# Letting table functions of one set change places in a scheduled decoder kernel

## The chip, the cores and the metric

The kernel runs on the 8 cores of one Trainium2 chip. Each core computes one of the eight batch elements, from the same weights, and the cores don't talk to each other. The metric is the device time of the slowest core in microseconds. A core has a matrix engine (PE, with its weight loads listed apart as PEld), a vector engine (DVE), an activation engine (ACT), GpSimd (POOL) and a queue for transfers (SP). Each engine runs its own list of instructions in the order in which they were written down, and waits on semaphores for the others.

## The reference, cut to what matters

For each batch element, x is a 2048 x 1024 matrix. There are two layers, and each mixer stands between two half-step SwiGLU blocks:

```
h = h + 0.5 * swiglu_ffn(rmsnorm(h), w_in, w_out)            # silu(gate) * up, width 2816
layer 0:  g = gelu_tanh(u @ w_in[:, :R] + b);  xb = conv4(u @ w_in[:, R:] + b)
          gate_x, gate_a = sigmoid(blockdiag(xb) + gate_b)   # four blocks of 256
          log_a = 8 * gate_a * log_sigmoid(lam);  a = exp(log_a)
          h_t = a_t * h_{t-1} + sqrt(1 - a_t^2) * gate_x * xb
          h = h + (h_t * g) @ w_out + b_out
layer 1:  p = softmax(q1 k1^T / 8) - lam * softmax(q2 k2^T / 8)     # causal, 8 heads
          o = rmsnorm(p @ v) per head;  h = h + o @ w_o
output:   rmsnorm(h)
```

The keys and values of layer 1 come from the stream after layer 0.

## The kernel before

Everything is held transposed: the residual stream is a tile of 8 x 128 partitions by 2048 tokens, cut into four blocks of 512 tokens. The stages follow one another: feed-forward, recurrent block (RG-LRU), feed-forward, feed-forward, differential attention, feed-forward. Norms of the next stage are mixed into the end of the one before.

The code first writes all operations down in program order, each with the bytes that it reads and writes, and with a guessed cost and latency. `schedule()` then plays the program through with these guesses, and sets the order of each engine's list anew. Among the first 24 operations of ACT that are still open (96 of PE, 24 of DVE, 16 of POOL, 1 of SP) it takes the one that could start first; starts within 0.12 us count as equal, and then the earlier one in the program wins. An operation is eligible when all that it depends on has been placed. Besides the true dependences there are some made by hand, the `extra` ones: transfers of SP keep their order, so do those of POOL, matmuls that write one PSUM bank keep theirs, and so do ACT's table functions. The true dependences alone decide which semaphores are waited for; the `extra` ones only shape the order. Operations of ACT without a table (Copy, Identity, Square) are free of the last rule.

`TABLE` (line 477) names three sets: "g" holds GELU and tanh, "e" exp and log, "s" SiLU. Where the set changes, the compiler puts an ACT_TABLE_LOAD into ACT's list. `schedule()` counts 1.4 us for it.

Three places matter here.

- **Feed-forward.** Each of 88 units has 16 matmuls and one SiLU, in the order of the matmuls. Norms between them (`norm_ln`, line 563: a log and an exp) change the set twice.
- **Recurrent block** (`emit_rg`). It goes in eight steps of four channel groups. A step first has a run of set "g": four GELUs of the step before (`gb`, line 803) and eight tanhs (`gates`, line 791), between which the fourth group's convolution result is copied to bf16 on ACT (`cast`, line 785). Then comes a run of set "e": four times exp, exp, log, exp (`decay1`, `decay2`). DVE has the convolution (`conv`), a product with the gate (the lambda that `gates` returns), the scan (line 828) and the evictions; POOL the casts and three products.
- **Attention** (`emit_attn`). A step multiplies 128 keys with 512 queries of one head for both maps (`s_stage`, line 1110), takes two exps into bf16 (line 1121), and multiplies with the values of the step (`pv_stage`). The score matmuls use three PSUM banks in turn. PE fills up with the projections of the next pair of heads (`Filler`). When 512 queries of a head are done, an epilogue follows, 32 in all: copies out of PSUM (lines 1146, 1149), reciprocals and scalings on DVE (`epi_1`, `epi_2`), the sum of squares (`epi_3`, the reduction in line 1167), then `epi_4` on ACT, a log and an exp over 128 x 4 numbers, then scalings on DVE (`epi_5`, its instructions carry line 505) and four transposes on PE (`epi_6`, line 488), copied back in line 1184. All exps and logs of the attention, and of the norms at its end, are of set "e", with no other table function between them: 640 large exps and 64 small operations of `epi_4` are one run.

Helpers give most instructions their line: 480 is a matmul, 488 a transpose, 496 an activation, 505 and 508 a tensor_scalar, 513 a scalar_tensor_tensor, 517 a tensor_tensor, 525 a copy, 531 a transfer.

The lines that the steps of the argument touch:

```
1110 def s_stage(i):
...
1121     ACT(pt[:, mp, c0:NB], PS((2 * i + mp) % 3, c0, NB), AF.Exp, scale=0.125)
1170 def epi_4():
1171     ACT(dv("rs4", 0, 4), dv("ss4", 0, 4), AF.Ln, bias=EPS, scale=1.0 / 128.0)
1172     ACT(dv("rs4", 0, 4), dv("rs4", 0, 4), AF.Exp, scale=-0.5)
 799     ACT(pgx, pgx, AF.Tanh, bias=dv("hgb", n * 4 + jj), scale=0.5)
 807     ACT(g, pb, AF.Gelu_apprx_tanh, bias=cv("rg_b_in", ch))
```

Of the kernel before, what the change touches and what calls it, by code (L numbers as in the profile page):

```python
# [118 lines left out]
class Prog:  # L119
# [59 lines left out]
    def schedule(self):  # L179
        everything = sorted((op for e in self.ENGS for op in self.ops[e]), key=lambda o: o.seq)  # L180
        extra = {}
        last = {}
        for op in everything:
            keys = []
            if op.eng == "sp":
                keys.append("sp")
            elif op.dma_sem is not None:
                keys.append("pooldma")
            if op.table is not None:
                keys.append("table")  # L190
            for (ar, lo, hi) in op.banks:
                keys.append(("bank", lo // 2048))
            extra[id(op)] = [last[k] for k in keys if k in last]
            for k in keys:
                last[k] = op
        before = {id(op): {id(o): o for o in op.all + extra[id(op)]} for op in everything}
# [9 lines left out]
        table = None  # L206
# [47 lines left out]
        while seq < total:  # L254
# [7 lines left out]
            key, st, op = pick  # L262
# [3 lines left out]
            if op.table is not None and op.table != table:  # L266
                table = op.table
# [1135 lines left out]
```

How the kernel before makes its waits and increments, by code:

```python
            def run(e, engobj):  # L356
                for op in self.ops[e]:
                    todo = waits[id(op)]
                    if op.fn is None:
                        for key, v in todo:
                            engobj.wait_ge(sems[key], v)
                        continue
                    for key, v in todo[1:]:
                        engobj.wait_ge(sems[key], v)
                    ins = op.fn(engobj)
                    if todo:
                        first = ins[0] if isinstance(ins, list) else ins
                        first.wait_op(sems[todo[0][0]], todo[0][1], "sem-ge")
                    if op.dma_sem is not None:
                        for one in (ins if isinstance(ins, list) else [ins]):
                            one.then_inc(sems[op.dma_sem], 16)
                    elif op.inc:
                        ins.then_inc(sems[e], 1)
```

## Time and profile before

| what | us |
|---|---|
| median of 3 runs | 2929.39 |
| lowest and highest run | 2925.45 and 3268.63 |
| the profiled execution's own time | 2928.01 |
| its span on the slowest core (core 5) | 2926.5 |
| spans of the 8 cores | 2920.4 to 2926.5 |
| busy: PE, DVE, ACT, POOL | 2694.1, 1403.6, 924.3, 415.2 |

The span runs from the first to the last instruction of the core. Busy times are of the slowest core. PE's busy time hides that a matmul takes about twice as long while the granted clock is 0.5. The stages can be found by the windows: the recurrent block from about 540 to 840 us, attention's steps from about 1875 to 2400 us.

### The profile page before, as it was taken

How to read it: one execution, taken by the hardware profiler on the slowest of the kernel's cores; microseconds unless marked ns; L12 is line 12 of the kernel's file. 1: busy time of each engine (PE TensorE's matmuls, PEld its weight loads, DVE VectorE, ACT ScalarE, POOL GpSimd, SP SyncE). 2: the span in 40 equal slices, each digit the busy share in tenths (PEclk: the TensorE clock that was granted, in tenths of full speed). 3: DMA queues.
4: the chain of work that ended last, by engine and by line, in shares of the span. 5: the costliest groups of instructions: out<-in, count | busy, mean ns of one | idle time of the engine just before them, and what ended most of it. 6: DMA issues, size and time to landing. Idle time of an engine off the chain costs nothing.

```text
span 2926.5 us, 33237 instructions; the slowest of 8 cores (2920.4 to 2926.5 us)
## 1 busy us (share of the span) xinstructions
PE 2694.1 (92%) x13792; PEld 1196.1 (41%) x13792; DVE 1403.6 (48%) x2390; ACT 924.3 (32%) x1742; POOL 415.2 (14%) x564
## 2 busy tenths in 40 slices
PE   3999999877799999999999999899988899999997
PEld 1444444232334433443444444355545444444442
DVE  2233333888953234447333345856465443333346
ACT  3110111676651100132011114367767643011113
POOL 1100000045531100000000000122222111000000
PEclk9999999989999999999999999899999999999998
DMA  8517440300035423332433123411114142334213
GB/s 166 55 15 94 44 43 1 44 0 1 8 40 55 43 22 37 37 29 32 49 43 43 18 34 101 116 37 30 23 30 120 62 47 21 41 43 44 24 20 115
DMA packets 230855, 133.56 MB, mean 46 GB/s; under 512 B 187824, under 2 KB 197296, under 8 KB 230576
## 3 DMA queue, kind: packets, MB, share of 16 engines
q0 software_dynamic: 200192, 82.85, 26.1%
q1 hardware_dynamic: 30512, 48.59, 5.3%
q8 instruction: 108, 1.77, 0.2%
q14 instruction: 43, 0.35, 0.0%
HBM read 189.08 MB, written 16.78 MB: 70 GB/s over the span
## 4 chain that ended last, share of the span: by engine, by line
PE 72%; DVE 17%; ACT 5%; DMA 3%; issue 1%; POOL 1%; SPq 0%; DVEq 0%; POOLq 0%; ACTq 0%
PE ps L480 72%; DVE R L513 9%; ACT R L496 4%; DVE R L517 3%; DMA R<-ffn_w_in 2%; DVE R L828 1%; DVE R L505 1%; POOL R L517 1%; DVE R L508 1%; ACT L496 1%; DVE EC L1167 1%; DVE EC L525 1%; DMA R<-diff_w_o 0%; ACT EC L496 0%; DVE R L525 0%
## 5 line engine op out<-in xcount | busy, mean ns | idle before, releaser
L480 PE MATMUL ps<-R 128*128 128x512 bf16 (+3 forms) x13440 | 2656.2, 354 | 180.8 <-ACT R L496 61.1
L480 PEld LDWEIGHTS ps<-R 128*128 128x128 bf16 (+1 forms) x13440 | 1171.3, 98 | 1629.5 <-DVE R L513 281.5
L496 ACT ACTIVATE R<-ps 128x512 bf16<-128x512 f32 (+2 forms) x1020 | 528.4, 557 | 1623.1 <-PE ps L480 1548.2
L517 DVE TENSOR_TENSOR R<-R,ps 128x512 bf16<-128x512 f32 x352 | 241.6, 687 | 808.9 <-PE ps L480 680.5
L513 DVE SCALAR_TENSOR_TENSOR R<-ps,R 128x512 f32<-128x512 f32 x672 | 451.8, 690 | 354.6 <-PE ps L480 345.8
L513 DVE SCALAR_TENSOR_TENSOR R<-R,EC 128x512 bf16<-128x512 f32 (+2 forms) x480 | 307.5, 687 | 69.0 <-ACT R L496 66.5
L531 POOL DMA_DIRECT2D R<-ffn_w_in x88 | 109.4, 1255 | 1488.7 <-PE ps L480 1487.8
L496 ACT ACTIVATE R<-R 128x512 bf16<-128x512 f32 (+1 forms) x300 | 174.6, 622 | 170.6 <-DVE R L513 89.7
L517 POOL TENSOR_TENSOR R<-R,EC 128x128 bf16<-128x128 bf16 x256 | 106.1, 433 | 357.8 <-ACT R L496 354.8
L517 DVE TENSOR_TENSOR R<-ps,R 128x512 f32<-128x512 f32 x160 | 104.2, 684 | 93.5 <-PE ps L480 93.1
L517 POOL TENSOR_TENSOR R<-R 128x512 bf16<-128x512 f32 (+1 forms) x88 | 120.5, 1385 | 65.6 <-ACT R L496 43.7
L480 PE MATMUL ps<-R,EC 128*128 128x512 bf16 x224 | 86.6, 402 | 26.2 <-ACT R L496 23.3
L1149 DVE COPY R<-ps 128x387 f32<-128x387 f32 x64 | 35.8, 559 | 106.2 <-PE ps L480 105.6
L496 ACT ACTIVATE R<-ps,EC 128x512 f32<-128x512 f32 x96 | 64.7, 683 | 57.8 <-PE ps L480 27.6
L505 DVE TENSOR_SCALAR R<-R,EC 128x128 bf16<-128x128 f32 (+2 forms) x264 | 66.8, 311 | 21.7 <-ACT EC L496 13.2
L517 DVE TENSOR_TENSOR R<-R 128x512 bf16<-128x512 f32 (+1 forms) x96 | 65.9, 716 | 9.6 <-DMA R<-R 8.6
L531 POOL DMA_DIRECT2D R<-ffn_w_out x88 | 49.5, 660 | 47.5 <-PE ps L480 47.5
L828 DVE TENSOR_TENSOR_SCAN R<-R,EC 128x512 f32<-128x512 f32 x32 | 49.6, 1549 | 9.5 <-POOL R L517 9.2
L496 ACT ACTIVATE R<-R,EC 128x512 f32<-128x512 f32 x64 | 51.8, 809 | 1.2
L480 PEld LDWEIGHTS ps<-R,EC 128*128 128x128 bf16 x224 | 21.7, 98 | 67.4 <-ACT R L496 46.3
L496 ACT ACT_TABLE_LOAD x35 | 44.9, 1283 | 1.7 <-PEq L396 1.1
L496 ACT ACTIVATE EC<-EC 128x4 f32<-128x4 f32 (+2 forms) x67 | 13.9, 207 | 70.7 <-DVE EC L1167 58.9
(31 smaller groups left out, 269.6 us busy)
## 6 DMA issues: line engine op xcount, KB each, us to landing
R<-ffn_w_in POOLq DMA_DIRECT2D x88, 512.0 KB, 9.2
R<-ffn_w_out POOLq DMA_DIRECT2D x88, 256.0 KB, 12.8
R<-xT SPq DMA_DIRECT2D x4, 2048.0 KB, 26.5
h_spill<-R SPq DMA_DIRECT2D x4, 2048.0 KB, 7.7
R<-R SPq DMA_DIRECT2D x256, 32.0 KB, 1.9
R<-h_spill SPq DMA_DIRECT2D x4, 2048.0 KB, 14.2
outT<-R SPq DMA_DIRECT2D x4, 2048.0 KB, 7.7
R<-rg_w_in POOLq DMA_DIRECT2D x2, 2048.0 KB, 28.2
```

The costliest lines, as they stand in the source:

```text
L480: op = P.add("pe", lambda e: e.matmul(out.ap, lhsT.ap, rhs.ap, start=start, stop=stop, skip_group_check=shared), reads=[lhsT, rhs], writes ...
L496: P.add("act", lambda e: e.activation(out.ap, in_.ap, func, bias=_a(bias), scale=_a(scale)), reads=rd, writes=[out], cost=0.08 + 0.00083 * ...
L505: P.add(eng, lambda e: e.tensor_scalar(out.ap, in0.ap, _a(s1), None, op0), reads=rd, writes=[out], cost=ew(eng, in0))
L508: P.add(eng, lambda e: e.tensor_scalar(out.ap, in0.ap, _a(s1), _a(s2), op0, op1), reads=rd, writes=[out], cost=ew(eng, in0))
L513: P.add(eng, lambda e: e.scalar_tensor_tensor(out.ap, in0.ap, _a(s), in1.ap, op0, op1), reads=rd, writes=[out], cost=ew(eng, in0) + 0.06)
L517: P.add(eng, lambda e: e.tensor_tensor(out.ap, in0.ap, in1.ap, op), reads=[in0, in1], writes=[out], cost=ew(eng, in0))
L525: P.add(eng, lambda e: e.tensor_copy(out.ap, in_.ap), reads=[in_], writes=[out], cost=ew(eng, in_))
L531: return P.add(eng, lambda e: e.dma_start(out=oa, in_=ia), reads=reads, writes=writes, dma=sem, cost=1.2 if eng == "pool" else 0.1, lat=2. ...
L828: P.add("dve", lambda e: e.tensor_tensor_scan(u.ap, a_.ap, u.ap, h0.ap, ALU.mult, ALU.add), reads=[a_, u, h0], writes=[u], cost=1.2)
L1149: P.add("dve", lambda e, src=src, dst=dst: e.tensor_copy(dst.ap.rearrange("p a b -> p (a b)"), src.ap), reads=[src], writes=[dst], cost=0.45)
L1167: P.add("dve", lambda e: e.tensor_reduce(s4.ap, SQF[:, :, :].ap, mybir.AxisListType.X, ALU.add), reads=[SQF[:, :, :]], writes=[s4], cost=0.6)
```

## The change

In `schedule()` the key "table" is gone. Before, each table function depended on the table function just before it in the program, so that ACT had all of them in program order. Now the program's table functions are cut into runs, a run being as many as follow each other with the same set; a table function depends on every one of the run before its own (`run_before`), and on none of its own run. Within a run the planner may place them as it does any other operation. Costs, look-ahead and true dependences stay the same, and so do all instructions; what can differ is the order of the five lists.

```diff
         last = {}
+        run, run_before, run_of = [], [], None
         for op in everything:
...
             if op.table is not None:
-                keys.append("table")
+                if op.table != run_of:
+                    run_before, run, run_of = run, [], op.table
+                run.append(op)
...
             extra[id(op)] = [last[k] for k in keys if k in last]
+            if op.table is not None:
+                extra[id(op)] += run_before
```

## Rows read from the trace of the kernel before

**Rows 1.** The page: busy time by engine, and the chain's shares by engine.

```profile
PE 2694.1 (92%) x13792; PEld 1196.1 (41%) x13792; DVE 1403.6 (48%) x2390; ACT 924.3 (32%) x1742; POOL 415.2 (14%) x564
...
PE 72%; DVE 17%; ACT 5%; DMA 3%; issue 1%; POOL 1%; SPq 0%; DVEq 0%; POOLq 0%; ACTq 0%
```

**Rows 2.** Windows: start:end, length, busy by engine; then PEclk, DMA share, GB/s.

```profile
75.00:540.00 465.00, 458.05 (x2075) 194.01 (x2073) 169.75 (x253) 69.58 (x116) 34.09 (x38) 1.00 0.38 42
540.00:840.00 300.00, 231.06 (x926) 89.49 (x925) 258.05 (x359) 202.91 (x304) 147.16 (x117) 0.91 0.11 13
...
1875.00:2400.00 525.00, 476.51 (x3910) 264.53 (x3911) 297.78 (x753) 350.50 (x821) 117.13 (x271) 0.95 0.23 51
```

**Rows 3.** Waits, 1875:2400: engine, line, whom it waited for; us, times, longest.

```profile
ACT EC L496 <- DVE EC L1167: 58.9, 26, 4.1
...
PE ps L480 <- ACT R L496: 23.7, 17, 3.1
...
DVE R L505 <- ACT EC L496: 13.2, 12, 2.0
PEld ps L488 <- DVE R L505: 13.2, 19, 2.8
...
PE ps L488 <- DVE R L505: 8.6, 7, 2.7
```

**Rows 4.** Timeline of ACT, 2125.5:2133: start, us, line, tiles, count, idle before.

```profile
2126.92 0.45 ACT L496 ACTIVATE R<-ps 128x128 bf16<-128x128 f32 x2 [0.38 <-PE ps L480]
2130.24 0.45 ACT L496 ACTIVATE EC<-EC 128x4 f32<-128x4 f32 x2 [2.88 <-DVE EC L1167]
2130.59 2.04 ACT L496 ACTIVATE R<-ps 128x512 bf16<-128x512 f32 x4
```

**Rows 5.** Timeline of PE, 2123.5:2133.

```profile
2123.16 5.56 PE L480 MATMUL ps<-R 128*128 128x512 bf16 x42
2131.22 0.39 PE L480 MATMUL ps<-R 64*128 64x512 bf16 x1 [2.50 <-ACT R L496]
```

**Rows 6.** Groups of ACT, 1875:2400, shapes apart: count, busy, mean ns, idle before.

```profile
L496 ACT ACTIVATE R<-ps 128x512 bf16<-128x512 f32 x448 | 240.2, 597 | 53.3 <-PE ps L480 51.3
```

**Rows 7.** Windows in attention, without and with an epilogue's stall.

```profile
2093.00:2118.00 25.00, 24.90 (x260) 17.13 (x258) 5.74 (x18) 22.69 (x53) 3.12 (x8) 1.00 0.01 2
2118.00:2143.00 25.00, 20.80 (x163) 10.93 (x161) 17.54 (x46) 13.78 (x37) 7.52 (x19) 0.93 0.16 32
```

**Rows 8.** Window of the recurrent block's six middle steps.

```profile
592.00:814.00 222.00, 173.09 (x708) 68.72 (x708) 200.50 (x265) 147.84 (x224) 121.44 (x94) 0.92 0.03 3
```

**Rows 9.** Waits, 592:814.

```profile
ACT R L496 <- DVE R L513: 31.3, 7, 5.4
...
ACT R L496 <- POOL R L517: 23.2, 7, 4.3
...
DVE R L513 <- ACT ps L496: 8.2, 10, 1.6
...
DVE R L525 <- ACT R L496: 3.8, 4, 1.5
```

**Rows 10.** Timeline of ACT, 688:710: one run of set "g".

```profile
689.86 0.69 ACT L496 ACTIVATE R<-ps,EC 128x512 f32<-128x512 f32 x1
693.59 0.69 ACT L496 ACTIVATE R<-ps,EC 128x512 f32<-128x512 f32 x1 [3.05 <-POOL R L517]
698.67 0.63 ACT L496 ACTIVATE R<-R 128x512 bf16<-128x512 f32 x1 [4.39 <-DVE R L513]
...
707.79 1.28 ACT L496 ACT_TABLE_LOAD   x1
```

**Rows 11.** Timeline of ACT, 573:582: the first step, tanhs without GELUs.

```profile
573.94 1.28 ACT L496 ACT_TABLE_LOAD   x1
...
578.64 1.65 ACT L496 ACTIVATE R<-R,EC 128x512 f32<-128x512 f32 x2
580.31 1.28 ACT L496 ACT_TABLE_LOAD   x1
```

## The prediction

> **What bounds the kernel now.** I read the page first. PE is busy for 2694.1 us and 72% of the chain that ended last is PE [rows 1], so an order on ACT can only pay where PE, or what PE waits for, stands behind ACT. The windows by stage show where PE has room. In a feed-forward stage it is busy 458.05 of 465 us; there is nothing to win. In the recurrent block it is busy 231.06 of 300 us and DVE 258.05, so that DVE is the engine that sets the pace there. In attention PE is busy 476.51 of 525 us, DVE 297.78, ACT 350.50: PE sets the pace, with 48.5 us of gaps [rows 2]. About 2% (58 us) is what a measurement of this kernel can tell from no change.
>
> Then I read the waits of these two stages. In attention one is on ACT and odd: its small 128 x 4 operations waited 26 times, 58.9 us in all, for the reduction of line 1167, and PE waited 17 times, 23.7 us, for ACT's large activations [rows 3]. The timeline shows how the two belong together: ACT stops at 2127.37, sits 2.88 us in front of the small log, and behind it runs four 512-column exps at a stretch, which had all they needed [rows 4]. PE stops at 2128.72 and waits 2.50 us for one of those exps, since its next score matmul needs that PSUM bank [rows 5]. So the old chain of table functions holds exps behind a log that waits for DVE.
>
> In the recurrent block ACT waits 23.2 us for POOL and 31.3 us for DVE's line 513 in six steps [rows 9]. One run of set "g" shows it: the first GELU, 3.05 us of waiting, the second GELU, 4.39 us, the bf16 copy, and the tanhs only after that [rows 10].
>
> **The change part by part.** It adds and removes no instruction; every term below is a wait.
>
> *Feed-forward and norms.* SiLUs come in the order of PE's banks, and a norm's exp depends on its log. In a run of these there is nothing that could overtake, and the borders of runs are kept. Cost nothing. The cover is that PE has next to no idle time there; where a queue moves by a few operations, I allow 2 us either way.
>
> *Attention, the small log.* An exp that is ready may now stand ahead of the log in ACT's list. The planner takes it, since by its rule the earliest start wins, and the log's start lies behind the whole DVE chain of the epilogue. What it can give back is the time that PE waited for ACT, 23.7 us [rows 3]. From below: behind the stall of 2.88 us stood 2.04 us of ready exps [rows 4], so 0.71 of the stall can be filled at once, and 0.71 x 23.7 = 16.8 us. From above: as soon as the exps drain, PE fills the banks again, and the whole 23.7 us goes. I take the middle, 20 us. What is late next: DVE's scalings of `epi_5` already wait 12 times, 13.2 us, for the small exp, and PE's transposes wait for them, 7 times 8.6 us as matmuls and 19 times 13.2 us as weight loads [rows 3]. Those stay, as the reduction isn't earlier.
>
> *Attention, the clock.* In a stretch without a stall the granted clock is 1.00 (2.4 GHz) and PE is busy 24.90 of 25 us. In the stretch after it, with the stall, PE is busy 20.80 us and the clock is 0.93, a mean of 1.2 and 2.4 GHz [rows 7]. Over the stage the mean is 0.95 [rows 2]; 0.05 x 525 = 26 us is what the lower level takes at most. If it goes in the measure in which PE's idle time goes, 20 of 48.5 us, that is 11 us; if the clock falls for other gaps, nothing. Part of the low time is idle anyway, so I take 5 us.
>
> *Recurrent block.* Tanhs may now stand ahead of the waiting GELUs and, so, ahead of the copy. That shortens ACT's run, but DVE is busy 200.50 of 222 us in the six middle steps [rows 8], and its operations aren't fewer. What DVE waited for ACT there is 8.2 + 3.8 = 12.0 us [rows 9]: the end above. For the end below there is a price that this order can add, a table load. In the first step, where the run of set "g" holds no GELU, a load stands in front of the tanhs, then two exps run without a further load, and a load stands only before the log [rows 11]. In the step of rows 10 the load stands before the exps. So the set that is loaded for a leading tanh isn't the one that is loaded for a leading GELU, though the code gives both the letter "g". If a tanh is placed first in a run, the GELU behind it needs a load more, 1.28 us [rows 10], and seven steps have both: 7 x 1.28 = 9.0 us of loss. The first GELU of a step had no wait in the row shown, and wins a tie by its place in the program; so I put this far below one half. Between +12.0 and -9.0 I take 3 us of gain, a little over the middle, as tanhs that fill a wait are what the two largest rows of ACT's waits offer.
>
> The Trainium skill, "ScalarE: Activation LUTs", section "Table sets: the hidden batching unit", says the same of the sets and against this change: tanh is in the set with exp, and one should batch by set, not by function. Rows 11 agree as far as they go. The same page of the Trainium skill, section "What ACT_TABLE_LOAD costs", gives some 2.66 us for a switch with its drain; by that the loss would be 18.6 us instead of 9.0.
>
> *Sum.* 20 + 5 + 3 = 28 us. The profiled execution took 2928.0 us (span 2926.5), 1.4 us under the median of the runs; its 2928.0 - 28 = 2900 is about 2901 on the median's scale, -1.0%.
>
> **The rivals.**
>
> *The wait moves to the transposes (slower).* Place: the end of each epilogue. A log that becomes ready just after two exps were placed ahead of it waits for both, 2 x 240.2/448 = 1.07 us [rows 6], and so do `epi_5` and PE's transposes, which PE meets in its order. 32 epilogues x 1.07 = 34.3 us. With the 20 us gained, no gain on the clock, and 3 us of the recurrent block, that gives 2929.4 + 34.3 - 23 = 2941. It decides from where more than two epilogues in three pass the delay on to PE. For it: 19 of 32 groups of transposes have a wait for DVE already. Against it: the planner takes the log as soon as it is ready, so that on the mean it stands behind one half of an exp rather than two, and many transposes have matmuls of the projections in front of them.
>
> *A tanh leads (smaller gain).* The 9.0 us above instead of the 3 us gained: 2929.4 - 25 + 9 = 2913. For it: the two different loads. Against it: the first GELU is seldom late.
>
> *More comes off.* All 23.7 us of PE's waits, 11 us of clock, 12.0 us in the recurrent block: 2929.4 - 46.7 = 2883. For it: the same reordering serves both stages and DVE's chain would start earlier. Against it: DVE's 90% there, and other gaps of PE in attention.
>
> *The order stays as it was.* If the guessed costs let the log be ready when ACT comes free, the planner's list is the old one: 2929. Against it: 26 stalls of 32 on the chip, of a mean 2.3 us, are more than a wrong guess of some tenths.
>
> **How the numbers follow.** Forecast (2888 to 2918): 0.46. More comes off: 0.19, most of it at 2872 to 2890. A tanh leads: 0.13. Transposes: 0.13, spread from 2925 to 2950 by the share of epilogues. Order unchanged: 0.09. The predicted time is the forecast's, 2901. The range from 2872 to 2940 leaves out about 0.05 below and 0.06 above. Faster by over 2% is under 2871: the far end of the third rival, 0.08. Slower by over 2% is over 2988; only a failure in both stages at once gets there, 0.03. The rest, 0.89, lies within 2%.
>
> **What would show the steps.** In the waits of attention, the row of ACT's small operations for line 1167 falls from 58.9 us to below 20, and PE's for ACT from 23.7 to a few us; a stall that stays should be short. The window of attention shortens by 20 to 30 us, with the clock at 0.96 or more. The rows of transposes waiting for DVE keep their size; if they grow by more than 15 us, the first rival is at work. Table loads stay at two in a step of the recurrent block; three mean a leading tanh. There the ACT timeline shows tanhs in front of the second GELU, and DVE's busy share stays near 90%. The forecast is wrong if PE's waits in attention for DVE or POOL rise by what those for ACT fall, or if the recurrent block moves by more than 12 us.

## The result, and the profile after

The changed kernel is faster by 1.1%: the ratio to the kernel before is 0.989, with a 95% interval from 0.9861 to 0.9918. Its runs lie at 2893.4 to 2896.7 us, the profiled one at 2895.4 us, against 2925 to 2929 us before. In some executions the cores of a die, or a few of them, have a lower granted clock for a time; those runs, and in the experiments below such cores of a profile, are left out. All profiles below are of core 5, with core 1 where it says so.

Where the time went is seen from windows cut at the same places in both kernels. The first line below is attention with what stands around it, from the table load ahead of its norms to the load after it; the second is the last stretch. The columns are start:end, length, busy time of PE, PEld, DVE, ACT and POOL, PEclk, DMA share and GB/s. Before:

```profile
1785.70:2426.10 640.40, 575.69 (x4396) 310.10 (x4393) 379.19 (x888) 391.24 (x898) 118.72 (x274) 0.95 0.26 63
...
2426.10:2926.50 500.40, 472.31 (x2119) 198.51 (x2118) 198.03 (x296) 86.16 (x141) 31.45 (x35) 0.98 0.31 45
```

After:

```profile
1777.80:2391.90 614.10, 573.59 (x4395) 310.55 (x4393) 378.40 (x888) 393.13 (x897) 118.43 (x274) 0.96 0.26 66
...
2391.90:2892.10 500.20, 472.38 (x2119) 198.80 (x2118) 197.97 (x296) 86.19 (x141) 31.44 (x35) 0.98 0.31 45
...
75.00:540.00 465.00, 458.11 (x2077) 194.27 (x2075) 168.95 (x252) 69.60 (x118) 34.09 (x38) 1.00 0.36 42
540.00:840.00 300.00, 237.51 (x961) 92.53 (x961) 266.71 (x373) 207.14 (x307) 153.63 (x117) 0.90 0.12 15
```

Attention is 640.4 - 614.1 = 26.3 us shorter. PE's busy time there falls by 2.1 us only, so 24.2 us are gaps that closed. The last stretch and the first feed-forward stage [rows 2] are the same. What is left of the 34 us between these two cores' spans was gone before attention: the recurrent block does more in the same 300 us (PE 237.5 against 231.1, DVE 266.7 against 258.1 [rows 2]).

Two operations serve as a ruler for both stages: the 32 scans of the recurrent block and the 32 reductions of the epilogues. Each line has the shortest, median and longest duration in ns, then the start of the first and of the last in us. Before and after:

```profile
L828 DVE TENSOR_TENSOR_SCAN R<-R,EC x32: 1270/1280/2304, 586.2 to 832.6; 128x512 f32<-128x512 f32 x32
...
L1167 DVE TENSOR_REDUCE EC<-R x32: 685/686/689, 1887.9 to 2377.1; 128x4 f32<-128x512 f32 x32
```

```profile
L833 DVE TENSOR_TENSOR_SCAN R<-R,EC x32: 1271/1279/2283, 587.0 to 825.6; 128x512 f32<-128x512 f32 x32
...
L1172 DVE TENSOR_REDUCE EC<-R x32: 685/686/687, 1877.9 to 2342.4; 128x4 f32<-128x512 f32 x32
```

The scans took 246.4 us from first to last and take 238.6 now, 7.8 less. The reductions took 489.2 and take 464.5, 24.7 less. Lines are shifted by five in the changed kernel: 496 is 501, 1167 is 1172, 505 is 510, 488 is 493.

The waits of attention (1875 to 2370 us) answer to [rows 3]; the columns are engine and line, whom it waited for, us in all, times, longest:

```profile
ACT EC L501 <- DVE EC L1172: 18.0, 22, 4.3
...
PEld ps L493 <- DVE R L510: 10.0, 17, 1.2
...
DVE R L510 <- ACT EC L501: 8.1, 12, 1.6
...
PE ps L493 <- DVE R L510: 5.4, 9, 0.9
PE ps L485 <- ACT R L501: 2.5, 6, 0.8
```

ACT's wait for the reduction fell from 58.9 to 18.0 us, and PE's wait for ACT from 23.7 to 2.5 us. The longest stall, 4.3 us, is as long as before. The timeline of ACT at the epilogue that [rows 4] showed tells how:

```profile
2104.96 0.45 ACT L501 ACTIVATE R<-ps 128x128 bf16<-128x128 f32 x2 [1.46 <-PE ps L485]
2106.05 2.06 ACT L501 ACTIVATE R<-ps 128x512 bf16<-128x512 f32 x4 [0.64 <-PE ps L485]
2108.41 0.45 ACT L501 ACTIVATE EC<-EC 128x4 f32<-128x4 f32 x2 [0.30 <-DVE EC L1172]
2108.77 1.07 ACT L501 ACTIVATE R<-ps 128x512 bf16<-128x512 f32 x2
```

The four exps that stood behind the small log stand ahead of it now. Not all four were ready at once: the first began 0.64 us after ACT came free, when PE had its scores done. The stall before the log is 0.30 us instead of 2.88, and PE's own gap at this place, in PE's timeline, is 0.85 us instead of 2.50 [rows 5]:

```profile
2101.70 6.85 PE L485 MATMUL ps<-R 128*128 128x512 bf16 x43
2109.40 0.61 PE L485 MATMUL ps<-R 64*128 64x512 bf16 x1 [0.85 <-ACT R L501]
```

In the recurrent block the run of set "g" that answers to [rows 10] has three tanhs between the second GELU and the copy:

```profile
686.23 1.28 ACT L501 ACT_TABLE_LOAD   x1
687.53 0.69 ACT L501 ACTIVATE R<-ps,EC 128x512 f32<-128x512 f32 x1
691.04 0.69 ACT L501 ACTIVATE R<-ps,EC 128x512 f32<-128x512 f32 x1 [2.82 <-POOL R L522]
691.62 0.65 ACT L501 ACTIVATE ps<-ps,EC 128x512 f32<-128x512 f32 x1
692.20 0.69 ACT L501 ACTIVATE R<-ps,EC 128x512 f32<-128x512 f32 x1
692.76 0.67 ACT L501 ACTIVATE ps<-ps,EC 128x512 f32<-128x512 f32 x1
697.12 0.63 ACT L501 ACTIVATE R<-R 128x512 bf16<-128x512 f32 x1 [3.68 <-DVE R L518]
...
704.90 1.28 ACT L501 ACT_TABLE_LOAD   x1
```

From the first GELU to the next load this run takes 17.4 us, against 17.9 us in [rows 10]. The waits for POOL and DVE are still there in this run: nothing fills the first, and the tanhs fill 1.8 us of the second. In four of the seven runs that hold both functions, tanhs stand ahead of the second GELU, too. The first two lines below are such a run (the operation that writes PSUM in place is a tanh, the one that waits for POOL is the second GELU); the last line is the second GELU of the same step before:

```profile
654.97 0.65 ACT L501 ACTIVATE ps<-ps,EC 128x512 f32<-128x512 f32 x1
...
658.87 0.69 ACT L501 ACTIVATE R<-ps,EC 128x512 f32<-128x512 f32 x1 [2.65 <-POOL R L522]
```

```profile
660.80 0.69 ACT L496 ACTIVATE R<-ps,EC 128x512 f32<-128x512 f32 x1 [4.16 <-POOL R L517]
```

### The profile page after: what moved, and what is told of

The parts are those of the page before. It is cut to its first block, busy times and chain, and to the rows that moved or that the text cites. A ratio compares the mean times of both kernels' runs of the same rounds, so it can differ in the third digit from the quotient of the medians.

```text
span 2893.8 us, 33247 instructions; the slowest of 8 cores (2890.3 to 2893.8 us)
## 1 busy us (share of the span) xinstructions
PE 2689.1 (93%) x13792; PEld 1196.8 (41%) x13792; DVE 1403.6 (49%) x2390; ACT 926.9 (32%) x1742; POOL 419.6 (15%) x564
## 4 chain that ended last, share of the span: by engine, by line
PE 74%; DVE 18%; ACT 4%; DMA 2%; issue 1%; POOL 1%; SPq 0%; DVEq 0%; POOLq 0%; ACTq 0%
PE ps L485 74%; DVE R L518 9%; DVE R L522 3%; ACT R L501 3%; DMA R<-ffn_w_in 1%; DVE R L833 1%; DVE R L510 1%; POOL R L522 1%; DVE R L513 1%; DVE EC L530 1%; DVE R L530 0%; DVE R L1154 0%; ACT L501 0%; DVE EC L1172 0%; ACT R L1151 0%
## 5 line engine op out<-in xcount | busy, mean ns | idle before, releaser
L485 PE MATMUL ps<-R 128*128 128x512 bf16 (+4 forms) x13440 | 2651.2, 353 | 155.3 <-DVE R L518 47.4
L501 ACT ACT_TABLE_LOAD x35 | 44.9, 1283 | 1.7 <-PEq L401 1.1
L966 ACT ACTIVATE R<-ps 128x256 bf16<-128x256 f32 x64 | 25.0, 390 | 32.8 <-PE ps L485 28.2
```

The costliest lines, as they stand in the source:

```text
L485: op = P.add("pe", lambda e: e.matmul(out.ap, lhsT.ap, rhs.ap, start=start, stop=stop, skip_group_check=shared), reads=[lhsT, rhs], writes ...
L501: P.add("act", lambda e: e.activation(out.ap, in_.ap, func, bias=_a(bias), scale=_a(scale)), reads=rd, writes=[out], cost=0.08 + 0.00083 * ...
L966: P.add("act", lambda e: e.activation(dst.ap, src.ap.rearrange("p (a b) -> p a b", a=2), AF.Copy), reads=[src], writes=[dst], cost=0.3)
```

## The experiments

The theory was: the small log of the epilogues held exps back that were ready; taking it out of the way is nearly all of attention's gain, and the recurrent block's 7.8 us come from set "g". The rivals: the planner's guess that each chained table function starts 0.1 us late; a chance order somewhere else. Ten kernels were run, each timed against the kernel before. The ruler of scans and reductions gives for each (in us, last start less first start):

| kernel | ratio (interval) | scans | reductions | ACT for the reduction, times |
|---|---|---|---|---|
| before | 1 | 246.4 | 489.2 | 58.9, 26 |
| changed | 0.989 (0.9861 to 0.9918) | 238.6 | 464.5 | 18.0, 22 |
| e1_only_e | 0.9876 (0.9825 to 0.9928) | 243.2 | 463.7 | 17.4, 21 |
| e2_only_g (core 1) | 1.0006 (0.9975 to 1.0038) | 242.3 | 489.1 | 59.0, 26 |
| e3_small_log | 0.9902 (0.9866 to 0.9939) | 246.2 | 466.3 | 20.7, 23 |
| e4_log_border | 0.9964 (0.9934 to 0.9993) | 238.6 | 490.2 | 58.5, 26 |
| e5_no_lat | 0.9987 (0.9977 to 0.9998) | 243.5 | 491.2 | 59.3, 25 |
| e6_tanh_leads | 0.9894 (0.9877 to 0.991) | 241.7 | 462.5 | 18.1, 22 |
| e7_late_log | 0.9948 (0.9934 to 0.9963) | 246.6 | 475.5 | 31.8, 20 |
| e8_costs | 0.9857 (0.9841 to 0.9874) | 245.1 | 467.0 | 12.6, 7 |
| e9_keep_lat | 0.9928 (0.9894 to 0.9962) | 242.6 | 467.9 | 20.5, 23 |
| e10_ffn_costs | 0.9805 (0.979 to 0.982) | 238.6 | 466.5 | 17.8, 21 |

The ratios can't be compared with each other to some tenths of a per cent, since the kernel before itself took 2923 to 2959 us beside e1 to e4, 2924 to 2929 us beside e5 to e8, and 2934 to 2956 us beside e9 and e10. So the ruler decides what a stage did. On it the cores of one kernel agree within 1.2 us for the scans in nine of the twelve kernels and within 3.7 us in the others (e1, e2, e3), and within 7 us for the reductions.

**One set at a time.** e1_only_e frees set "e" and chains the others, e2_only_g frees set "g":

```diff
             if op.table is not None:
                 ...
                 run.append(op)
+                if op.table != "e":        # "g" in e2_only_g
+                    keys.append("table")
```

> Only table functions of set e (exp, log) may change places; those of sets g and s keep the old chain. Theory (the small log of the epilogues held the exps back, and this is most of the gain): attention's steps stay 26 us shorter, the recurrent block is as before or within 3 us of it; about 2903 us, ratio 0.991. Rival (most of the gain comes from the recurrent block, and attention only moves with it): 2920 us or more, ratio 0.997 or above.

> Only table functions of set g (GELU, tanh) may change places; exps and logs keep the old chain. Theory: the recurrent block ends 8 us earlier as in the changed kernel, attention keeps its 26 waits for line 1167 with about 59 us; about 2921 us, ratio 0.997. Rival (the block's gain needs the exps' freedom too, or is a mere shift): 2929 us, ratio 1.000.

Set "e" alone gives all of attention's gain (463.7), and set "g" none of it (489.1). But the recurrent block answers to both: 3.2 us less with "e" free, 4.1 us with "g" free, 7.8 with both. The expectation that all of it, 8 us, is due to set "g" was wrong.

**The small log alone, and all but the small log.** e3_small_log frees only the 64 operations of `epi_4`; the exps and every other table function stay chained. e4_log_border is the opposite: everything is free, but the small operations are borders that no exp may cross.

```diff
 # e3_small_log, on the changed kernel (small is set for the two operations of epi_4)
                 run.append(op)
+                if not op.small:
+                    keys.append("table")
...
 # e4_log_border, on the changed kernel
-                if op.table != run_of:
-                    run_before, run, run_of = run, [], op.table
+                if (op.table, op.small) != run_of:
+                    run_before, run, run_of = run, [], (op.table, op.small)
```

> The old chain stays for every table function but the 64 small ones of the epilogues, which keep only the borders of runs. Theory: ACT's wait for line 1167 falls from 59 to below 20 us and attention is 22 to 27 us shorter; about 2904 us, ratio 0.991. Rival (the gain comes from exps that the planner starts a tenth of a microsecond earlier each, since a chained operation waits for the guessed latency of the one before): the 576 and more exps stay chained here, so little is gained; 2920 us or more.

> As the changed kernel, but the small log and exp of an epilogue are a border: all exps before them come first, all after them wait. Theory: the stalls of line 1167 are back at 50 to 60 us, attention is as long as before, only the recurrent block's 8 us stay; about 2921 us, ratio 0.997. Rival (the guessed latency): the exps are free among themselves, so most of the gain stays; 2905 us or less.

These two part the causes. With the log alone free, attention takes 466.3 us against 464.5 in the changed kernel, so it has 22.9 of 24.7 us of the gain, and the recurrent block none (246.2). ACT's wait of 20.7 us missed the expected "below 20" by a little. With the log as a border attention has no gain (490.2), while the recurrent block has all of it (238.6). The waits of e3_small_log and of e4_log_border in attention show that PE follows:

```profile
ACT EC L504 <- DVE EC L1175: 20.7, 23, 4.0
...
PE ps L488 <- ACT R L504: 3.5, 7, 0.7
```

```profile
ACT EC L502 <- DVE EC L1173: 58.5, 26, 4.1
...
PE ps L486 <- ACT R L502: 21.1, 15, 3.1
```

**The guessed latency.** In the old chain, the planner started a table function 0.1 us after the end of the one before it. e5_no_lat keeps the chain and drops this guess, e9_keep_lat keeps the guess and drops the chain:

```diff
 # e5_no_lat, on the kernel before
-                        if done[k] > t:
-                            t = done[k]
+                        d = done[k]
+                        if o.table is not None and op.table is not None and o not in op.all:
+                            d -= o.lat
+                        if d > t:
+                            t = d
 # e9_keep_lat, on the changed kernel
...
-                st = max(t, nxt[e])
+                st = max(t, nxt[e], table_end if op.table is not None else 0.0)
...
             done[id(op)] = end
+            if op.table is not None:
+                table_end = end
```

> The old chain in program order, but the planner lets the next table function start at the end of the one before, without the guessed latency of 0.1 us. Theory: the log still stands in the way; within 6 us of 2929, ratio 0.998 to 1.002, with ACT's wait for line 1167 at 50 us or more. Rival (the guessed latency): ratio 0.992 or below.

> As the changed kernel (no order within a run), but the planner still lets a table function start only 0.1 us after the table function before it, as the old chain did by its guessed latency. Theory (freedom alone makes attention's gain, and a part of the recurrent block's gain, 3 of 8 us, comes from the guess): attention from the load ahead of its norms to the load after it stays at 614 to 618 us, the scans of the recurrent block take 241 to 243 us instead of 238.6; about 2899 us. Rival (freedom makes the block's gain too): 238 to 239 us, 2895 us.

In attention the guess counts for little: 491.2 us with the chain and no guess, 467.9 with the guess and no chain, 3.4 us more than in the changed kernel. (From load to load e9_keep_lat takes 619.9 us, just over the expected 614 to 618.) The recurrent block does answer to it: 243.5 us without the guess alone, 242.6 without the chain alone, 238.6 without both. So some 3 to 4 us of its 7.8 are a by-product of the change: the planner stops to count 0.1 us between two table functions that the trace shows back to back, and lays the other engines' lists differently.

The two parts don't work in the same way. These are the windows from the first scan to the last in e5_no_lat and in e9_keep_lat:

```profile
584.40:827.90 243.50, 193.51 (x782) 75.95 (x783) 213.83 (x286) 170.15 (x257) 136.13 (x106) 0.90 0.07 7
```

```profile
583.70:826.30 242.60, 193.79 (x782) 77.07 (x783) 219.46 (x287) 171.34 (x257) 138.35 (x106) 0.90 0.07 7
```

Before, DVE is busy for 217.1 us of this stretch and its waits add up to 27.5 us. Without the guess the waits are as long (28.0 us), but as many operations (286) keep DVE busy 3.3 us less; without the chain the waits fall to 21.3 us, and DVE is busy 2.3 us more. Why DVE's operations take more or less time in another order was not followed up.

**A log that is written later.** e7_late_log keeps the old chain and moves the small log one step down in the program, with what follows it:

```diff
-                    todo.append((i + 3, epi_4))
-                    todo.append((i + 3, lambda onb=onb: epi_5(onb)))
-                    todo.append((i + 4, lambda onb=onb, h=h, qb=qb: S.at_boundary.append(
+                    todo.append((i + 4, epi_4))
+                    todo.append((i + 4, lambda onb=onb: epi_5(onb)))
+                    todo.append((i + 5, lambda onb=onb, h=h, qb=qb: S.at_boundary.append(
```

> The old chain, but the program writes the epilogue's small log, exp and the scalings after them one step (two large exps) later, and the transposes one step later too. Theory: the stall of ACT shrinks by about the time of two exps, 1.07 us, in each of 26 epilogues, from 59 to about 30 us, and PE's wait for ACT from 24 to under 10 us; attention 12 to 20 us shorter, 2909 to 2917 us, ratio 0.993 to 0.996. Rival (freedom in the order, not the log's place, makes the gain): no change.

The wait fell to 31.8 us, the ratio is 0.9948, both as expected: two exps ahead of the log bring 13.7 us in attention with no freedom at all. The place of the log is the cause, and freedom is the better way to find it. PE's wait for ACT missed: it is 15.9 us, where under 10 were expected.

```profile
ACT EC L496 <- DVE EC L1167: 31.8, 20, 4.0
...
PE ps L480 <- ACT R L496: 15.9, 15, 2.0
```

**A tanh in front.** e6_tanh_leads adds one hand-made dependence to the changed kernel: the GELUs of a step wait, in the planner, for the step's first tanh.

```diff
 # lead is "gelu" for the GELUs and "tanh0" for the first tanh of a step
...
+        for op in everything:
+            if op.lead == "gelu":
+                gelus.append(op)
+            elif op.lead == "tanh0":
+                for o in gelus:
+                    extra[id(o)].append(op)
+                gelus = []
```

> As the changed kernel, but in each run of set g with GELUs a hand-made dependence puts the step's first tanh ahead of the first GELU. Theory of the prediction (the set loaded for a leading tanh lacks the GELU): 7 table loads more, 42 in all, and the recurrent block 5 to 12 us longer than in the changed kernel; about 2904 us against 2895. Rival (one set holds both, and the first step's loads have another reason): 35 loads, within 3 us of the changed kernel.

The theory fell. The kernel has 35 loads, as all the others have, and the ACT timeline shows a run that begins with a tanh (the operation that writes PSUM in place), with no load in front of the GELUs behind it (the one that waits for POOL is the second):

```profile
655.38 1.28 ACT L510 ACT_TABLE_LOAD   x1
656.67 0.66 ACT L510 ACTIVATE ps<-ps,EC 128x512 f32<-128x512 f32 x1
657.26 1.26 ACT L510 ACTIVATE R<-ps,EC 128x512 f32<-128x512 f32 x2
660.69 0.69 ACT L510 ACTIVATE R<-ps,EC 128x512 f32<-128x512 f32 x1 [2.17 <-POOL R L531]
...
674.60 1.28 ACT L510 ACT_TABLE_LOAD   x1
```

The next load, at 674.60 us, ends the run. All loads of the kernel, with their number, busy time and mean in ns:

```profile
L510 ACT ACT_TABLE_LOAD x35 | 44.9, 1283 | 1.7 <-PEq L410 1.1
```

The scans take 241.7 us, 3.1 more than in the changed kernel; that is the price of the order, not of a load.

**Better guesses.** e8_costs raises the planner's guesses for DVE and POOL in the changed kernel to what the trace shows. e10_ffn_costs raises only DVE's, and only while the feed-forward stages are written down (S.stage_ffn is true there):

```diff
 # e8_costs
-            return 0.07 + width(r) * (0.00222 if eng == "pool" else 0.00104)
+            return 0.12 + width(r) * (0.00248 if eng == "pool" else 0.00112)
 # scan 1.2 to 1.5, line 1172's reduction 0.6 to 0.69, copies 0.45 to 0.56, STT + 0.02
 # e10_ffn_costs
+            return 0.12 + width(r) * 0.00112 if eng == "dve" and S.stage_ffn else (as it was)
 # and STT + 0.02 while S.stage_ffn is true
```

> As the changed kernel, with the planner's guesses for DVE and POOL raised to what the trace shows (a POOL product of 512 columns 1.39 us, a scan 1.5 us, small DVE operations 0.1 us more). Theory: ACT's 17 us of waits for the reduction that stay in attention come from a guessed DVE chain that is too short; they fall below 8 us, but PE waits only 3 us for ACT by now, so the time stays within 6 us of 2895. Rival (better guesses help the recurrent block as well): 2885 us or less.

> As the changed kernel, with the planner's guesses for DVE raised (0.05 to 0.07 us and 8% by width) while the feed-forward stages are written down, and the old guesses in the recurrent block and attention. Theory (in the kernel with all guesses raised the feed-forward stages and the last stretch gained about 16 us, and the recurrent block and attention lost 11): 2878 to 2884 us, the scans at 238 to 240 us and attention at 614 to 618 us. Rival (the guesses help by a chance order that goes with the rest): 2890 us or more.

For e8_costs the theory missed: ACT's wait for the reduction fell to 12.6 us, not below 8, but in 7 times instead of 22, and the time fell by 10 us more, for another reason. The gain is outside the two mixers, while the recurrent block gave 6.5 us back (245.1) and attention 2.5 (467.0). e10_ffn_costs keeps the one and avoids most of the other, as its ruler shows:

```profile
L834 DVE TENSOR_TENSOR_SCAN R<-R,EC x32: 1270/1279/2283, 582.0 to 820.6; 128x512 f32<-128x512 f32 x32
...
L1173 DVE TENSOR_REDUCE EC<-R x32: 685/686/689, 1867.7 to 2334.2; 128x4 f32<-128x512 f32 x32
```

Against the changed kernel the first scan comes 5.0 us earlier, the stretch from the last scan to the first reduction is 5.2 us shorter, and the one from the last reduction to the end of the span (2875.1 us) 8.8 us shorter; the scans take the same time and the reductions 2.0 us more. From load to load attention takes 620.3 us, over the expected 614 to 618. Why the raised guesses help in the feed-forward stages was not followed up. It is the fastest version here: its runs take 2877 to 2879 us, 0.6% less than the 2893 to 2897 us of the changed kernel. Its ratio of 0.9805 makes the step look larger, since the kernel before was slower beside it (2934 to 2956 us).

## Why the prediction was right or wrong

The predicted 2901 us stand against some 2895 us, within the range, and the direction of the sum is right. Two steps failed. The first is the one from the sum to the verdict: "What bounds the kernel now" took 2% (58 us) as what a measurement can tell from no change, and "How the numbers follow" put 0.89 on "within 2%", so that the prediction as a whole forecast a change that can't be told from none. The runs in the result agree within 0.15% for either kernel, those of the kernel before (2925.45, 2929.39 and the profiled 2928.01 us) were on record with the prediction, and the interval is 0.3% wide on either side. By these numbers the -28 us of the sum, -1.0%, were a forecast of "faster", and -1.1% is what was measured. The second is a term of the sum, the recurrent block: 3 us were forecast and 7.8 measured. The total came as near as it did partly by luck, since a clock term that was too large stood in for gaps that the sum didn't have.

*Attention, the small log.* Right, in mechanism and size. The term was 20 us, with 16.8 and 23.7 as its ends. PE's wait for ACT fell by 21.2 us. e3_small_log and e4_log_border show that the log is the cause. The step that derived the lower end from the exps that were ready behind the stall nearly fits what the timeline shows: just these four exps moved ahead, though the first of them had to wait 0.64 us for PE.

*What is late next.* "Those stay" was too cautious: DVE's wait for the small exp fell from 13.2 to 8.1 us, and the transposes' matmul wait from 8.6 to 5.4 us. So the slower rival, in which the log would hold up the transposes, had its sign wrong. In the row shown the four exps end 0.30 us before the log can start, and 22 of 32 epilogues still have a stall there (18.0 us in all); in those the log isn't held up by an exp.

*Attention, the clock.* Too large. The term was 5 us; PE's busy time fell by 2.1 us from window to window, and the mean granted clock rose from 0.95 to 0.96. A lower level shows in the busy time as longer matmuls: before, the 64-row score matmuls of 512 columns took 387 ns each from 2093 to 2118 us, at a granted clock of 1.00 (2.4 GHz), and 604 ns from 2133 to 2135 us, at 0.50 (1.2 GHz). The gaps that closed gave 24.2 us, 3.0 us more than PE's wait for ACT alone; the shorter waits for `epi_5`'s scalings, which the prediction had left as they were, are 3.2 us for the transposes alone. That the sum of the two terms, 25 us, is near the measured 26.3 is luck in its second term.

*Recurrent block.* The mechanism held, the size was off: 3 us were forecast, 7.8 were measured. From the first scan to the last, before and after:

```profile
586.20:832.60 246.40, 191.97 (x782) 75.92 (x783) 217.12 (x286) 170.66 (x257) 135.65 (x106) 0.92 0.06 6
```

```profile
587.00:825.60 238.60, 192.27 (x785) 76.74 (x786) 217.11 (x287) 171.31 (x257) 141.37 (x106) 0.90 0.07 7
```

DVE is busy for 217.1 us in both, so what went is waiting. Its waits in these two windows, before (the 8.2 and 3.8 us of [rows 9] are the same here) and after:

```profile
DVE R L828 <- POOL R L517: 9.2, 4, 4.0
...
DVE R L513 <- PE ps L480: 3.4, 5, 1.0
DVE R L513 <- ACT R L496: 2.9, 2, 1.4
```

```profile
DVE R L833 <- POOL R L522: 7.0, 4, 3.0
...
DVE R L518 <- ACT ps L501: 6.0, 3, 2.4
DVE R L518 <- PE ps L485: 5.5, 4, 2.2
...
DVE R L530 <- ACT R L501: 1.2, 2, 1.0
```

DVE's waits for ACT fell from 14.9 to 7.2 us, by 7.7; those for POOL fell by 2.2 and those for PE rose by 2.1. So the prediction had the right wait, and two errors in its size. Its upper end of 12.0 us left out the third row, 2.9 us for line 513, which stands in the window of [rows 9], too. And its lower end of -9.0 us, which pulled the middle down to 3, rested on the extra table load, while e6_tanh_leads shows that no such load appears when a tanh leads. From [rows 11] the prediction drew too much: the set that a load brings is not fixed by the function right behind it. In that first step no GELU follows, and a load came that also served the next two exps; where GELUs follow, a load in front of a tanh serves them too. That the choice looks at what follows fits both; how far it looks was not tried. The Trainium skill, "ScalarE: Activation LUTs", section "Table sets: the hidden batching unit", asks to batch activation calls by set. The loads were 35 before, after and in e6_tanh_leads, so the change broke no batch.

The term also missed the guess of 0.1 us, by which some 3 to 4 us of the gain came (e5_no_lat, e9_keep_lat). The working had said that costs stay the same, and had not seen that the old dependence carried a guessed latency with it.

*The signs.* ACT's own waits in that block moved less: in its middle steps (592 to 814 us before, 592 to 805 us after) those for POOL fell from 23.2 to 18.1 us and those for DVE from 31.3 to 25.0 [rows 9]:

```profile
ACT R L501 <- DVE R L518: 25.0, 7, 4.6
ACT R L501 <- POOL R L522: 18.1, 7, 3.4
```

DVE is busy for 196.59 of these 213 us, 92% against 90% [rows 8]: it still sets the pace, as the working said. The tanhs in front of the second GELU came in four of seven steps only, and not all stalls that stay in attention are short.

*Feed-forward and norms.* Nothing, as forecast: 458.1 us of PE in the first window before and after. The rival of an unchanged order is refuted by the timelines.

## What to carry to other kernels

A small operation on an in-order engine that waits for a long chain elsewhere is worth as much as the work that stands behind it and is ready: read what runs back to back right after the stall, and how long the bound engine waited for it. A rule of order that is kept for one reason (few table loads) should bind only where that reason holds, at the borders of a set. When a planner's dependence is removed, its guessed latency goes with it, and the guesses themselves are worth testing stage by stage: here those for DVE in the feed-forward stages took another 17 us off the span, half of what the change took off.

## What the runs showed of the hardware that was not expected

A table load ahead of a tanh served GELUs as well (35 loads of 1283 ns each with either first), although the first step of the recurrent block showed a load ahead of tanhs that served exps and had to be followed by another before the log. Two exps of 512 columns from PSUM start 0.5 us apart though each lasts about 0.6 us (four in 2.06 us), so four of them take 2.06 of the 2.88 us that the stall had lasted.
